# Rounded float32 products whose moved columns are read by turns from two halves

## What was changed

No matmul, load or element-wise operation is added, removed or moved, on any engine. What changes is the order in which columns are read and where a column's result lies.

- The moved operand of 512 or 256 columns is read as column 0, column n/2, column 1, column n/2+1, and so on (`in_pairs`). The results are written to the bank one after the other, as before (`pairs_of` only gives the output the same shape). So columns t and t + n/2 of the product lie side by side in the bank.
- Whoever empties a bank reads it with a step of two elements (`unpaired`), first one half and then the other, and writes its own tile in two halves without a gap (`by_halves`).
- Where the moved operand is a weight (`project_rows`, `output`), the host lays each group of columns so that the product comes out in plain order (`paired`), and the emptying stays as it was.
- The sums of `spread` are read in another order of the same elements, with steps of 2 and of 256 elements in place of 128 and 256.
- Products of 128 moved columns (the key scores) and plain float32 products stay as they were.

```
+        def in_pairs(columns):
+            return columns.rearrange("p (a t) -> p t a", a=2)
+
+        def pairs_of(bank):
+            return bank.rearrange("p (t a) -> p t a", a=2)
+
+        def by_halves(tile):
+            return tile.rearrange("p (a t) -> p a t", a=2)
+
+        def unpaired(bank):
+            return bank.rearrange("p (t a) -> p a t", a=2)
...
+            def paired3(out, a, b, start, stop, **more):
+
+                return product3(pairs_of(out), a, [in_pairs(part) for part in b], start, stop, **more)
+
             def project(out, rhs, nk=KD, k0=0, k_all=KD, ready=None):
...
-                    mm = product3(out, [part[:, k * P:(k + 1) * P] for part in w], rhs(k0 + k), k0 + k == 0,
-                                  k0 + k == k_all - 1)
+                    mm = paired3(out, [part[:, k * P:(k + 1) * P] for part in w], rhs(k0 + k), k0 + k == 0,
+                                 k0 + k == k_all - 1)
...
-                            mm = product3(out, lhs(k, s), [part[:, j * cols:(j + 1) * cols] for part in w], k == 0,
-                                          k == k_all - 1)
+                            mm = paired3(out, lhs(k, s), [part[:, j * cols:(j + 1) * cols] for part in w], k == 0,
+                                         k == k_all - 1)
...
                     for q in range(SPREAD):
-                        out = ps[2 + g % 2 * 2 + q // 2][:, q % 2 * TOK:(q % 2 + 1) * TOK].rearrange("p (a n) -> p a n", a=2)
-                        mm = pe.matmul(out, hot_rows[:, 1 + g % 2, q, :], hot_gated[:, g % 2, q], start=True, stop=True)
+                        out = pairs_of(ps[2 + g % 2 * 2 + q // 2][:, q % 2 * TOK:(q % 2 + 1) * TOK])
+                        mm = pe.matmul(out, hot_rows[:, 1 + g % 2, q, :], hot_gated[:, g % 2, q].rearrange("p a n -> p n a"),
+                                       start=True, stop=True)
...
-                            mm = product3(ps[4 + 2 * s + half][:, :],
-                                          [part[:, b, s * P:(s + 1) * P] for part in (weighed_hi, weighed_lo)],
-                                          [part[:, half * 512:(half + 1) * 512] for part in w], first, last,
-                                          skip_group_check=True)
+                            mm = paired3(ps[4 + 2 * s + half][:, :],
+                                         [part[:, b, s * P:(s + 1) * P] for part in (weighed_hi, weighed_lo)],
+                                         [part[:, half * 512:(half + 1) * 512] for part in w], first, last,
+                                         skip_group_check=True)
...
-                    act.activation(act_out[:, f % 2, 0:t], ps[f % 2][:, 0:t], func).then_inc(S["activated"], 1)
+                    act.activation(by_halves(act_out[:, f % 2, 0:t]), unpaired(ps[f % 2][:, 0:t]), func).then_inc(S["activated"], 1)
...
-                    sums = ps_pairs[1 + g % 2][:, :].rearrange("p (q a n) -> p a n q", q=SPREAD, a=2)
+                    sums = ps_pairs[1 + g % 2][:, :].rearrange("p (q n a) -> p a n q", q=SPREAD, a=2)
...
-                    a, b = act_out[:, f % 2, 0:t], ps[2 + f % 2][:, 0:t]
+                    a, b = by_halves(act_out[:, f % 2, 0:t]), unpaired(ps[2 + f % 2][:, 0:t])
...
+def paired(w, cols):
+
+    return np.ascontiguousarray(w.reshape(*w.shape[:-1], -1, cols // 2, 2).swapaxes(-1, -2)).reshape(w.shape)
+
+
 def row_units(w, cols):
 
+    w = paired(w, cols)
...
-    experts[:, :, 1] = a["peer_v_2"].reshape(2, P, NK, D).transpose(0, 2, 1, 3)
+    experts[:, :, 1] = paired(a["peer_v_2"], 512).reshape(2, P, NK, D).transpose(0, 2, 1, 3)
```

More of the change, by code:

```diff
@@ L695, in parts @@
                 def parts(n, k):
-                    return [part[:, k * P:(k + 1) * P] for part in w[n]], rhs[n](k)
+                    return [part[:, k * P:(k + 1) * P] for part in w[n]], [in_pairs(part) for part in rhs[n](k)]
+                banks = [pairs_of(out) for out in outs]
                 for k in range(KD // 2):
@@ L702, in project_first @@
                         a, b = parts(n, k)
-                        pe.matmul(outs[n], a[0], b[0], start=(k == 0), stop=False)
-                        pe.matmul(outs[n], a[1], b[0], start=False, stop=False)
+                        pe.matmul(banks[n], a[0], b[0], start=(k == 0), stop=False)
+                        pe.matmul(banks[n], a[1], b[0], start=False, stop=False)
                     wait("split")
@@ L707, in project_first @@
                         a, b = parts(n, k)
-                        pe.matmul(outs[n], a[0], b[1], start=False, stop=False)
+                        pe.matmul(banks[n], a[0], b[1], start=False, stop=False)
                 T["normed"].next(per_tile * (KD - KD // 2))
@@ L714, in project_first @@
                         a, b = parts(n, k)
[L715 removed]
+                        mm = product3(banks[n], a, b, False, k == KD - 1)
                     mm.then_inc(unit_used, 1)
@@ L1355, in to_sbuf @@
                     wait("unit_used")
-                    act.activation(out, ps[u % 4][:, 0:out.shape[-1]], func).then_inc(S["evacuated"], 1)
+                    act.activation(by_halves(out), unpaired(ps[u % 4][:, 0:out.shape[-1]]), func).then_inc(S["evacuated"], 1)
                     refill()
@@ L1441, in heads_to_sbuf @@
                 for u, (out, squared) in enumerate(parts):
-                    bank = ps[(first + u) % 4][:, 0:out.shape[-1]]
+                    bank = unpaired(ps[(first + u) % 4][:, 0:out.shape[-1]])
                     wait("unit_used")
-                    act.activation(out, bank, ACT.Copy)
-                    act.activation(squared, bank, ACT.Square).then_inc(S["evacuated"], 1)
+                    act.activation(by_halves(out), bank, ACT.Copy)
+                    act.activation(by_halves(squared), bank, ACT.Square).then_inc(S["evacuated"], 1)
                     refill()
@@ L1600, in held @@
                         wait(f"spilled{j // 2 % 2}", 16)
-                    act.activation(acts_out[:, j % 4, :], ps[j % 2][:, 0:TOK], ACT.Gelu).then_inc(S["gelu_done"], 1)
+                    act.activation(by_halves(acts_out[:, j % 4, :]), unpaired(ps[j % 2][:, 0:TOK]), ACT.Gelu)\
+                        .then_inc(S["gelu_done"], 1)
                     T["gelu_done"].next()
@@ L1787, in add_tile @@
             def add_tile(o, j, layer, sub, streams, x=x1):
-                for c, stream in streams:
-                    n0 = 0 if len(streams) == 1 else c.start
+                for n, (c, stream) in enumerate(streams):
                     col = ((layer * 9 + sub * 3 + 2) * KD) * 2 + stream
-                    out = x1[:, j, c] if x is x1 else x[:, j, :]
-                    ins = dve.scalar_tensor_tensor(out=out, in0=ps[4 + o][:, n0:n0 + TOK],
-                                                   scalar=mod[:, bass.ds(j * 2 + col, 1)], in1=x1[:, j, c],
+                    out, old = x1[:, j, c] if x is x1 else x[:, j, :], x1[:, j, c]
+                    if len(streams) == 2:
+                        bank = unpaired(ps[4 + o][:, :])[:, n, :]
+                    else:
+                        bank, out, old = unpaired(ps[4 + o][:, 0:TOK]), by_halves(out), by_halves(old)
+                    ins = dve.scalar_tensor_tensor(out=out, in0=bank, scalar=mod[:, bass.ds(j * 2 + col, 1)], in1=old,
                                                    op0=ALU.mult, op1=ALU.add)
```

38 lines of the change are left out of this document (21 added, 17 removed).

## The program it belongs to

```
def _swiglu(h, w13, w2):
    gte, up = jnp.split(h @ w13, 2, axis=-1)
    return (jax.nn.silu(gte) * up) @ w2
...
def retrieve(args):
    hc, ic, gc = args
    u = jnp.take(expert_u, ic, axis=0)
    a = jnp.einsum('cd,chkd->chk', hc, u)
    w = gc * jax.nn.gelu(a, approximate=False)
    return jnp.einsum('chk,chkd->cd', w, jnp.take(expert_v, ic, axis=0))
```

## The kernel as it stood

| | before |
|---|---|
| median of 3 runs | 3789.01 us |
| lowest and highest of the runs | 3777.58 and 3790.42 us |
| span of the profiled execution | 3780.2 us |
| PE busy in the span | 3736.5 us (99%) |
| DVE / ACT / POOL busy | 2803.7 us (74%) / 1752.6 us (46%) / 578.3 us (15%) |
| granted TensorE clock, mean | 0.997 of full |

### Profiler output for the unedited kernel

How to read it: one execution, slowest core, us unless ns; L and a number is a source line. 1 busy time by engine, 2 the same in 40 slices (tenths; PEclk the granted TensorE clock), 3 DMA queues, 4 the chain that set the end, 5 groups by cost and what they waited for, 6 DMA issues and landing times.

```text
span 3780.2 us, 68459 instructions
## 1 busy us (share of the span) xinstructions
PE 3736.5 (99%) x22846; PEld 3336.1 (88%) x22846; DVE 2803.7 (74%) x4901; ACT 1752.6 (46%) x2724; POOL 578.3 (15%) x244
## 2 busy tenths in 40 slices
PE   9999999999999999999999999999999999999999
PEld 7888888888888889998999999888889999998887
DVE  7867777777873466655489888888645798888888
ACT  3222323223322354456556777333455557774334
POOL 0000000000000000045685000000256770000000
PEclk9999999999999999999999999999999999999999
DMA  7544434454542314563456666666634466666665
GB/s 254 169 161 155 161 132 147 151 178 139 174 140 95 104 68 139 188 210 118 145 200 224 206 206 212 239 242 241 229 132 151 165 228 209 208 213 230 239 243 200
DMA packets 203723, 684.43 MB, mean 181 GB/s; under 512 B 22545, under 2 KB 24849, under 8 KB 194321
## 3 DMA queue, kind: packets, MB, share of 16 engines
q1 hardware_dynamic: 174738, 572.41, 45.6%
q10 hardware_dynamic: 28800, 109.59, 8.0%
HBM read 645.21 MB, written 36.70 MB: 180 GB/s over the span
## 4 chain that ended last, share of the span: by engine, by line
PE 92%; issue 2%; POOL 2%; DVE 2%; ACT 1%; DMA 1%; SPq 0%; POOLq 0%; DVEq 0%; ACTq 0%
PE bank L607 28%; PE bank L609 28%; PE bank L608 28%; POOL low L567 2%; PE bank L1190 2%; PE bank L816 1%; PE bank L794 1%; PE bank L703 0%; DVE low L1748 0%; PE bank L704 0%; PE bank L708 0%; PE bank L649 0%; DMA x<-in_x 0%; ACT high L1269 0%; DVE h L1727 0%
## 5 line engine op out<-in xcount | busy, mean ns | idle before, releaser
L1269 ACT ACTIVATE high<-raw 128x1024 fp32r<-128x1024 f32 x1044 | 1099.1, 1058 | 1260.2 <-PE bank L609 960.7
L607 PE MATMUL bank<-h_lo,high 128*128 128x256 f32 (+1 forms) x4080 | 1278.5, 313 | 7.4 <-DVE h_lo L1823 3.9
L609 PE MATMUL bank<-h_hi,low 128*128 128x256 f32 (+1 forms) x4080 | 1273.2, 312 | 0.0
L608 PE MATMUL bank<-h_hi,high 128*128 128x256 f32 (+1 forms) x4080 | 1271.9, 312 | 0.0
L1748 DVE TENSOR_TENSOR low<-raw,high 128x1024 fp32r<-128x1024 f32 x808 | 971.5, 1218 | 79.6 <-ACT high L1269 79.5
L567 POOL TENSOR_TENSOR low<-raw,high 128x1024 fp32r<-128x1024 f32 x240 | 578.1, 2416 | 2529.6 <-DVE low L1748 2310.3
L607 PEld LDWEIGHTS bank<-h_lo,high 128*128 128x128 f32 x4080 | 768.5, 188 | 56.9 <-DVE h_lo L1823 4.4
L608 PEld LDWEIGHTS bank<-h_hi,high 128*128 128x128 f32 x4080 | 768.9, 188 | 47.2 <-issue 0.7
L609 PEld LDWEIGHTS bank<-h_hi,low 128*128 128x128 f32 x4080 | 768.0, 188 | 46.5
L607 PE MATMUL bank<-low,weighed_hi 128*128 128x512 f32 x1024 | 399.1, 390 | 0.9 <-DVE weighed_lo L1748 0.9
L609 PE MATMUL bank<-high,weighed_lo 128*128 128x512 f32 x1024 | 398.8, 389 | 0.0
(11 more groups left out here) (322 smaller groups left out, 4810.0 us busy)
## 6 DMA issues: line engine op xcount, KB each, us to landing
raw<-in_experts SPq DMA_DIRECT2D x516, 512.0 KB, 3.4
raw<-in_w SPq DMA_DIRECT2D x176, 512.0 KB, 4.1
late_raw<-in_mod_late ACTq DMA_DIRECT2D x64, 1024.0 KB, 4.8
acts_spill<-acts_out ACTq DMA_DIRECT2D x128, 256.0 KB, 4.1
acts_in<-acts_spill SPq DMA_DIRECT2D x128, 256.0 KB, 3.4
raw<-in_w_in SPq DMA_DIRECT2D x56, 512.0 KB, 3.3
raw<-in_w SPq DMA_DIRECT2D x64, 384.0 KB, 3.1
raw<-in_w SPq DMA_DIRECT2D x64, 320.0 KB, 3.5
```

What stands on the lines that cost most here:

```text
L607: pe.matmul(out, a[0], b[1], start=start, stop=False, **more)
L608: pe.matmul(out, a[0], b[0], start=False, stop=False, **more)
L609: return pe.matmul(out, a[1], b[0], start=False, stop=stop, **more)
L1269: act.activation(high[:, slot * UNIT:(slot + 1) * UNIT], raw[:, slot * UNIT:(slot + 1) * UNIT], ACT.Copy)\
```

## Measured

The kernel now needs 2.8% less time.

The changed kernel takes 3680.49 us in the median (3676.07 to 3682.08, 4 runs) against 3787.65 us (3777.58 to 3790.42, 4 runs) of the kernel before: a ratio of 0.9721, 95% interval 0.9708 to 0.9735. That is 107 us or 2.8% faster. Forecast were 3648 us, 141 us less. The direction, the new distances between matmuls and the free emptying came as forecast; of the time that PE saves, more is given back elsewhere than the sum had.

A forecast was written before the change was run, and what follows sets the result against it. PE was taken as the bound, through the distances between its matmul starts. Reads save 154 us, less 9 for the choice and 4 for the first pass: 141 us, so 3648 us from 3789; forecast's own range 3604 to 3720, overall 3600 to 3830.

The forecast's parts named there:

- The distances: Between starts of PE's rounded matmuls: 217 ns forecast for 512 columns and 111.6 for 256, from 226.7 and 117.8.
- The lower end: Bound chosen for PE's new distances: 217 ns as in plain float32, 111.6 as the loads' pace; upper end 434 and 217.
- the 191 us beside the sum: Side estimate of PE's saving if matmuls reached the skill page's 215.8 and 109.2 ns.
- The sum of the reads: All counted rounded matmuls on PE: 84 us from 512 columns and 70 from 256, together 154 us; smaller groups left out.
- The emptying: ACT and DVE reading banks with a step of two elements: costed at nothing, on the path or off it.
- Nothing comes of it: Rival, chance 0.14: the loss hangs on loading the standing operand alone, so the time stays 3789 us, 4 either way.
- The reads halve: Rival, chance 0.15: jumping at every column halves the reading rate of all rounded products, 434 and 217 ns, 6690 us.
- The two streams get in each other's way a little: Rival, chance 0.07 (a little slower): halves placed badly cost 57 us at 512 columns and 38 at 256, 3884 us.
- the row that spoke for it: Earlier trace row with other tiles at both ports: 512 columns take 233.3 ns instead of 226.7.
- (a): Choice of experts: DVE gets no faster, so PE waits 4.6 us there in each of two layers, 9 us back.
- (b): Rest of the first expert pass, DVE at 93%: 4 us of waits over both layers, at most 25.
- (c): Second expert pass, 20 us becoming 19.1 with DVE at 16.94: nothing given back.

## Afterwards

### Why the prediction was right, and where its sum was off

**The distances.** Forecast were 217 and 111.6 ns; 215.9 and 111.8 were measured. The lower end, chosen from the plain float32 row, was right, and the argument behind it only in part. I reasoned that two slower streams show no loss. Then four streams should do as well; they take 283 ns, and plain float32 itself loses by the turns. The row was also misread: a plain float32 matmul leaves two records, so 217 ns are half a matmul, and 256 columns take 432 ns. The choice was good luck as much as reading: what counts is an innermost pair.

The formula of 215.8 and 109.2 ns that the prediction has from the Trainium skill (TensorE: Matmul & The Clock Gate, Back-to-back issue gap) is given there for an isolated matmul, not for a stream of loads and matmuls as here. So the 191 us beside the sum were not what that page says of this kernel; 215.9 and 111.8 ns were measured.

**The sum of the reads.** It was forecast at 154 us and is 169 by the counts. The small groups left out make about half of the difference (408 more matmuls of 512 columns and 744 of 256, 9 us), and the distance of 512 columns, a nanosecond under its neighbour's, about the other half (8,616 x 1.1 = 9 us); the distance of 256 columns takes 2 us back.

**The emptying** at nothing: right, 0.9993 to 1.0012 by its own run.

**The rivals.** "Nothing comes of it" fell with the distances. "The reads halve" has its true case in the step of two columns (451 ns, against 434 forecast), but two halves are not that case. "The two streams get in each other's way a little" fell. A standing operand that begins 16 bytes on gives the 233 ns of the row that spoke for it, and a moved operand that begins 16 bytes on 232; which of the two holds in that row is not shown. In the turned order the standing operand's start no longer matters (216 ns), and the products of that row stand 216 ns apart in the changed kernel.

**What is given back: the step that was mis-sized.** The prediction set 13 us against the 154; 68 came. By its terms:

- (a) The choice: forecast were 4.6 us per layer, because DVE is full up to the choice. The whole stretch from `turned` to the choice lost 16 and 18 us of what PE saved. A cut at its first `p_q` product divides it:

| | before | after | with half of GpSimd's work |
|---|---|---|---|
| `turned` to the first `p_q` product | 231.1 / 231.2 | 229.3 / 230.5 | 221.1 / 221.1 |
| first `p_q` product to the choice | 132.5 / 132.5 | 135.3 / 136.5 | 127.0 / 127.0 |
| in it: `p_q` to DVE's first `top` | 19.6 / 19.5 | 22.7 / 23.9 | 17.7 / 17.7 |
| in it: DVE's first `top` to the end of `choice` | 111.6 / 111.6 | 112.5 / 112.5 | 109.3 / 109.3 |

  In the first part 7 and 8 us were lost that had no term at all; half of GpSimd's work brings them back. In the second part 9 and 10 us were lost against a term of 4.6. There the mechanism was the forecast one: DVE comes last. From 1882 us to PE's transposes at 1978.9 the chain of waits of the changed kernel runs over DVE and its issue times alone. These are two of its pieces:

```profile
1940.23 4.13 DVE best_p L2325 x12
...
1972.74 4.43 DVE choice L2398
```

  What was mis-sized is the start: DVE's run begins 3 to 4 us later behind `p_q` than before, and takes 0.9 us more. With PE's waits filled, and so at full clock, it begins after 19.4 us as before. PE waits at the choice itself for only 1.5 us in each layer, since it has waited before and has run at half the clock for a part of the way:

```profile
PE bank L1219 <- DVE choice L2406: 3.0, 2, 1.5
```

  I took the rest as PE's. The earlier trace rows has POOL at 97.32 of the last 113 us, and I passed over it. With half of GpSimd's work DVE still comes last (PE waits 0.4 us for it), but it starts 5 to 6 us earlier and takes 3.2 us less.
- (b) The rest of the first expert pass: 4 us were set, with 25 as the bound. 16 were lost. DVE's load of 93% was seen and the middle of its bounds was not taken; the loss stands at `spread`: 5.8 us a layer in PE's wait for `hot_gated`, of which less work for DVE brings back 3.5, and 1.5 in the `spread` matmuls themselves, which did not get closer.
- (c) The second pass at nothing: 3 us were lost.
- Ahead of `turned` 11 us were lost that had no term. 4.0 of them are PE's wait for DVE's additions of the memory's squares, directly ahead of the cut (1.4 in the second execution of the changed kernel, none with half of GpSimd's work). Some 5 more differ from one execution to the next: the same steps took 1608.8 us in place of 1614.3 with less work for DVE in the expert layers, which come later. Where those are lost, and the last 2, stays open.
- From the end of layer 1 to `turned` of layer 2, 4 us, also without a term. It is the same wait of 4.0 us; the time falls back from 45.6 to 41.6 us with half of GpSimd's work and to 41.4 without the additions.

In sum 34 + 16 + 3 + 11 + 4 = 68 us.

The row that would have told more is in the chain of waits of the kernel before, from 1676 to 2040 us, by line:

```profile
by line: PE bank L607 25.0%; PE bank L608 24.6%; PE bank L609 24.6%; issue 5.7%; POOL low L567 5.3%; PE bank L816 1.9%; PE bank L794 1.4%; PE bank L1108 1.0%; PE bank L1041 1.0%; PE bank L1054 1.0%; PE bank L1093 0.9%; PE bank L1063 0.5%; P
```

GpSimd's low parts already stand in it, with 5.3% of 364 us or 19 us, all between 1675 and 1711 us, while PE is never idle for them for as long as a microsecond. Such a row names what is equally late, not what it costs: halving it before the change gained nothing. It points at what may come to light when PE gets faster.

### What to carry to other kernels

When a rounded float32 product is bound by PE, read its moved columns as two runs with the innermost count of two and the two columns at least 16 bytes apart, and let whoever empties the bank undo the order. Leave plain float32 products as they are, and don't take four runs: both lost time here. When such a small gain spreads over the whole kernel, cut the trace at the program's own steps and cost each stretch apart: the gain arrives where PE is the only one late, and the second engine of every stretch, not only the busiest, has to be checked at its new pace. A few per cent of another engine in the chain of waits of a stretch that PE fills to 98% is the warning to look for. When matmuls are added to keep the clock up, check that they end before the wait that they fill: here some didn't, and hid what the clock costs.

### What the runs showed of the hardware

- A rounded matmul of 512 moved columns: 227 ns in plain order, 216 with two runs by turns, 283 with four, 487 with eight, 451 with a step of two columns, 233 in plain order with the standing operand 16 bytes on.
- Plain float32 of 256 columns: two records to a matmul, 216 ns from one record to the next in plain order, 273 with two runs by turns.
- ACT and DVE read 512 columns of a bank with a step of two in the time of the plain order: 594 ns for 598 before, and 680 for 680.
- The same DVE addition of 128 x 256 values takes 2062 ns on average beside GpSimd instructions of 2.4 us, and 579 beside ones of 1.3 us.
- At the granted clock 0.50 (1845 to 1850 us of the changed kernel) rounded products of 128 columns start 213 ns apart, at full clock 112.
- At full clock rounded products start no closer than about 111 ns with 128 standing columns (128 moved columns 111, 256 in halves 112); with 64 standing columns 256 in halves take 109.
